# Seven low-weight subtractions of one product move from VectorE to GpSimd

**Trace summary.** One profiled execution on the slowest core, in us unless ns is written; L12 is line 12 of the kernel. 1 busy time (PEld: TensorE's weight loads), 2 busy tenths in 40 slices (PEclk: granted clock), 3 DMA queues, 4 the chain that ended last, 5 costly groups with the idle time before them and its releaser, 6 DMA issues.

```text
span 1740.2 us, 37287 instructions
## 1 busy us (share of the span) xinstructions
PE 1686.8 (97%) x13776; PEld 1594.9 (92%) x13776; DVE 1229.4 (71%) x2013; ACT 970.9 (56%) x1352; POOL 13.0 (1%) x20
## 2 busy tenths in 40 slices
PE   7999999999999999999999999999999999999997
PEld 7999999888999987569999999999999876799997
DVE  6887766587776687888776688776666665587764
ACT  4477744365775444206775446775455645477742
POOL 0000200000000000000000000000000000000000
PEclk9999999999999998999999999999999999999999
DMA  6577665433867554205666556667554432166662
GB/s 214 163 215 236 193 227 154 146 110 116 246 201 226 161 158 135 70 1 166 197 195 218 161 175 187 203 192 251 163 173 146 137 142 61 61 185 199 191 226 68
DMA packets 79547, 290.17 MB, mean 167 GB/s; under 512 B 9739, under 2 KB 12140, under 8 KB 79340
## 3 DMA queue, kind: packets, MB, share of 16 engines
q1 hardware_dynamic: 79468, 289.11, 53.1%
HBM read 288.03 MB, written 1.05 MB: 166 GB/s over the span
## 4 chain that ended last, share of the span: by engine, by line
PE 87%; DVE 9%; issue 2%; ACT 2%; DVEq 0%; DMA 0%; SPq 0%; ACTq 0%
PE bank L581 24%; PE bank L583 24%; PE bank L582 24%; DVE wlo L1553 2%; PE bank L869 2%; PE bank L856 1%; PE bank L810 1%; DVE conv_cv L1669 1%; PE bank L600 1%; PE bank L601 1%; PE bank L602 1%; PE bank L985 1%; DVE hy_z L1810 1%; PE bank L1081 1%; PE bank L1091 1%
## 5 line engine op out<-in xcount | busy, mean ns | idle before, releaser
L1185 ACT CAST whi<-raw 128x1024 fp32r<-128x1024 f32 (+1 forms) x490 | 539.2, 1102 | 330.0 <-PE bank L583 300.1
L581 PE MATMUL bank<-xq_h,whi 128*128 128x256 f32 x2384 | 664.1, 279 | 3.7 <-DVE wlo L1553 3.4
L583 PE MATMUL bank<-xq_l,whi 128*128 128x256 f32 x2384 | 657.7, 276 | 0.0
L582 PE MATMUL bank<-xq_h,wlo 128*128 128x256 f32 x2384 | 657.7, 276 | 0.0
L1553 DVE TENSOR_TENSOR wlo<-raw,whi 128x1024 fp32r<-128x1024 f32 (+1 forms) x491 | 629.9, 1283 | 6.3 <-ACT whi L1185 3.6
L581 PEld LDWEIGHTS bank<-xq_h,whi 128*128 128x128 f32 x2384 | 448.2, 188 | 14.1 <-issue 8.1
L582 PEld LDWEIGHTS bank<-xq_h,wlo 128*128 128x128 f32 x2384 | 448.1, 188 | 1.7 <-issue 1.7
L583 PEld LDWEIGHTS bank<-xq_l,whi 128*128 128x128 f32 x2384 | 448.0, 188 | 0.0
L583 PE MATMUL bank<-ffn_hl,whi 128*128 128x256 f32 x880 | 242.5, 276 | 0.0
L582 PE MATMUL bank<-ffn_hh,wlo 128*128 128x256 f32 x880 | 242.5, 276 | 0.0
L581 PE MATMUL bank<-ffn_hh,whi 128*128 128x256 f32 x880 | 242.4, 275 | 0.0
(11 more groups left out here) (342 smaller groups left out, 2379.7 us busy)
## 6 DMA issues: line engine op xcount, KB each, us to landing
raw<-in_w SPq DMA_DIRECT2D x414, 512.0 KB, 3.6
raw<-in_w SPq DMA_DIRECT2D x80, 704.0 KB, 4.1
att_bias<-in_bias SPq DMA_DIRECT2D x4, 512.0 KB, 5.5
hy_w<-in_filt_w SPq DMA_DIRECT2D x8, 256.0 KB, 5.5
hy_decay<-in_decay SPq DMA_DIRECT2D x4, 512.0 KB, 4.6
mla_uq<-in_uq SPq DMA_DIRECT2D x1, 1152.0 KB, 5.3
x<-in_xT SPq DMA_DIRECT2D x1, 1024.0 KB, 5.8
out<-x SPq DMA_DIRECT2D x8, 128.0 KB, 2.0
```

The source lines that it names most:

```text
L581: pe.matmul(ps, whi[:, slot, wc], hi[:, k, cols], start=first, stop=False)
L582: pe.matmul(ps, wlo[:, slot, wc], hi[:, k, cols], start=False, stop=False)
L583: mm = pe.matmul(ps, whi[:, slot, wc], lo[:, k, cols], start=False, stop=last)
L1185: nc.scalar.copy(slices(whi, p % RING, k, to), raw_slices(p % RING, k, to)).then_inc(panel_hi, 1)
```

**Old kernel.**

| | before |
|---|---|
| median of three (range), us | 1741.15 (1740.19 to 1745.28) |
| the profiled execution's own time, us | 1742.05 |
| its span, us | 1740.2 |
| PE / DVE / ACT / POOL busy, share of the span | 97% / 71% / 56% / 1% |
| granted TensorE clock, mean | 0.99 |
| GpSimd's mask adds, 128x256 f32, x16, mean of one (shortest to longest) | 797 ns (0.74 to 0.86 us) |
| long convolution's input product, us from the span's start | about 605 to 712 |

**Reference program.**

```python
def hyena_mixer(h, w_in, short_w, short_b, f_w1, f_b1, f_w2, f_b2, f_w3, f_freq, f_skip, w_out):
    v, x1, x2 = jnp.split(depthwise_conv3(h @ w_in, short_w, short_b), 3, axis=-1)
    h_freq = hyena_filters(seq, f_w1, f_b1, f_w2, f_b2, f_w3, f_freq)
    def long_conv(u, n):
        y = irfft(rfft(u, n=2 * seq) * h_freq[:, n], n=2 * seq)[:, :seq]
        return y + u * f_skip[n]
    z = x1 * long_conv(v, 0)
    z = x2 * long_conv(z, 1)
    return z @ w_out
```

**Change tried.** GpSimd gets, after its mask work, seven subtractions `wlo = raw - whi` of 128x1024 elements, for the panels of steps 5, 8, 11, 14, 16, 19 and 22 (panel numbers 3 higher). It waits for ScalarE's cast of the panel and counts up a semaphore of its own, `gpsimd_lo`. VectorE leaves its subtraction out in those steps. At the end of such a step, after the taps, it waits for GpSimd's count and writes one element with a memset that counts `panel_lo` up, so that the panels are still counted in order.

```diff
+GPSIMD_SPLITS = (5, 8, 11, 14, 16, 19, 22)
...
-    eps = sb("eps", [P, 2])
+    eps = sb("eps", [P, 3])
...
+    gpsimd_lo = sem("gpsimd_lo")
...
         mask_bias()
+        for step in GPSIMD_SPLITS:
+            p = PH["in2"].p0 + step + 3
+            pool.wait_ge(panel_hi, p + 1)
+            nc.gpsimd.tensor_tensor(wlo[:, p % RING, 0:K8 * P], raw[:, p % RING, 0:K8 * P],
+                                    whi[:, p % RING, 0:K8 * P].bitcast(F32), ALU.subtract).then_inc(gpsimd_lo, 1)
...
                 V.tensor_tensor(rz[:, 1:SEQ + 1], bank[(ph.b0 + j) % 4][:, 0:SEQ], rinv[:, A],
                                 ALU.mult).then_inc(bank_free, 1)
-                split_lo(ph, 0, i, j, k)
+                if i * 4 + j not in GPSIMD_SPLITS:
+                    split_lo(ph, 0, i, j, k)
 
                 dve.wait_ge(first_tap, TAPS["in2"] + j + 1 + 4 * i)
                 for t in (1, 2):
                     link(V.scalar_tensor_tensor(out=z, in0=rz[:, t:t + SEQ],
                                                 scalar=vec[:, bass.ds(VEC["c_conv"] + t * 24 + m, 1)], in1=z,
                                                 op0=ALU.mult, op1=ALU.add))
+                if i * 4 + j in GPSIMD_SPLITS:
+                    dve.wait_ge(gpsimd_lo, GPSIMD_SPLITS.index(i * 4 + j) + 1)
+                    V.memset(eps[0:1, 2:3], 0.0).then_inc(panel_lo, 1)
```

**Effect.** Slower: a run takes 0.51% more time than it did.

The changed kernel took 1749.56 us (median of 11 runs, 1748.27 to 1750.83), the kernel before 1741.06 us (11 runs): a ratio of 1.0051, 95% interval 1.0043 to 1.0058. The medians lie 8.5 us apart, the changed kernel being the slower. The range of the forecast ended at 1743.8 us.

A forecast was written before the change was run, and what follows sets the result against it. The kernel was taken as bound by TensorE (97% of the span), with VectorE nearly full beside it in the input product. Small gains and losses summed to within half a microsecond of zero: 1741.0 us, range 1738.0 to 1743.8.

The forecast's parts named there:

- VectorE's work counts only ahead of TensorE's two waits for the filter magnitudes, the other steps have room: Long convolution's input product: the change pays only where TensorE waits for VectorE, at magnitude waits of 1.19 and 3.62 us.
- The taps wait for ScalarE's first tap, so that hardly anything of the removed subtractions comes free: Listed steps: of 7.9 us taken off VectorE, 0.33 us comes free at step 5 and nothing at step 14.
- the forecast of +0.2 and -0.1 us: Net effect ahead of the decayed filters, memset included: step 5 about +0.2 us, step 14 about -0.1 us.
- The memset costs 0.1 us: Each listed step gains a one-element memset and its semaphore before the decayed filters, estimated at 0.1 us.
- GpSimd needs at most 3.4 us for a panel and nobody waits for it: GpSimd's subtraction of 1024 elements a partition: at most 3.4 us; step 14's panel ready by 660.9, before VectorE asks at 663.3.
- VectorE's own instructions beside those adds kept their length, so I expect no contention to speak of: Beside GpSimd's mask adds VectorE's instructions stayed at 0.42 us, so no contention to speak of was expected in the product.
- the way to the slower side: GpSimd's subtraction and VectorE slow each other, VectorE waits for GpSimd: some 7 us, 1748 us; slower by over 0.3%: 0.07.

**Why the prediction was wrong.**

The forecast was 1741.0 us, no change; the kernel took 1749.56 us, 8.5 us more. The cause is that a VectorE instruction with two SBUF inputs and a GpSimd subtraction, which reads SBUF, exclude each other. Each of the seven subtractions on GpSimd took 2.34 us or more, and while it ran, a VectorE instruction with two SBUF inputs stood still: a subtraction took 2.99 us instead of 1.22, the filter magnitudes 2.72 instead of 1.23, a pair of taps (additions of the short convolution) 2.68 to 3.07 instead of 1.00. The holds sum to 12.4 us on VectorE, where 8.5 us had been taken off it, and four of them stand in the two chains of work to the filter magnitudes for which TensorE waits: those waits grew from 1.19 and 3.62 us to 3.50 and 6.48. Shown by runs: with GpSimd's load cut to one element and all waits and memsets kept, 1740.28 us; with seven GpSimd subtractions on a buffer of their own added to the kernel before, for which nobody in the product waits, 1748.57 us against 1741.22; with memsets that only write in their place, and keep GpSimd busy for longer, 1740.66 us.

Step by step:

- **VectorE's work counts only ahead of TensorE's two waits for the filter magnitudes, the other steps have room: right in the main.** With only the four subtractions moved that run inside those two chains, TensorE's waits grew by 5.5 us and the kernel lost 8.4 us. With only the three others moved the waits for the magnitudes stayed as they were, but three other waits grew by 1.7 us in all (one of them, for the last output tile, is 3.3 us long before the change and was left out of the forecast), and the kernel lost 3.0 us. The room outside the chains was too small for holds of 1.7 to 2.1 us.
- **The taps wait for ScalarE's first tap, so that hardly anything of the removed subtractions comes free: right.** VectorE's step for output tile 5 was forecast to gain 0.2 us net. From its eviction to the decayed filters, the first link of the chain to the magnitudes, it took 2.50 us before (623.77 to 626.27), 2.22 us after (627.94 to 630.16), and 2.30 us with GpSimd's load taken out. In that last run TensorE's first wait was 0.98 us where it had been 1.19, and the second 3.70 where it had been 3.62: with GpSimd's load gone the forecast of +0.2 and -0.1 us holds. The seven removed subtractions were worth 0.9 us there, with an interval of 3.0 us gained to 0.3 us lost.
- **The memset costs 0.1 us: about right.** It takes 0.06 us. With GpSimd's load taken out, the step for tile 14 needed 2.69 us from eviction to decayed filters instead of 2.62.
- **GpSimd needs at most 3.4 us for a panel and nobody waits for it: right.** It took 2.34 us undisturbed and up to 2.72 when it started behind a VectorE instruction; VectorE never waited for its count.
- **"VectorE's own instructions beside those adds kept their length, so I expect no contention to speak of": this is the step that failed.** The sum had put the slowing of the two engines by each other at nothing; it measured 1.5 to 2.1 us for each of the seven subtractions. With GpSimd's load taken out the kernel took 1740.28 us, 0.7 us from the forecast. The VectorE instructions that I had looked at were not of the kind that is held, or had started first.

These are two places in the timeline of the kernel before where a mask add of GpSimd met VectorE:

```profile
204.49 0.74 POOL L1533 TENSOR_TENSOR att_bias<-att_bias,att_tab 128x256 f32<-128x256 f32 x1 [2.54 <-DVE wlo L1553]
205.00 0.42 DVE L1634 TENSOR_TENSOR gate<-bank,rinv 128x256 f32<-128x256 f32 x1 [0.59 <-PE bank L583]
...
206.48 0.42 DVE L1626 TENSOR_TENSOR ffn_hl<-hid,ffn_hh 128x256 f32 x1
```

The eviction at 205.00 started inside an add, but one of its inputs is in PSUM. The instruction at 206.48 has both inputs in SBUF, but it came first, and it was the add that started at 206.64 that was held: it took 0.86 us instead of 0.74. I took that 0.12 us for the full size of the contention; it was the end of a short instruction seen from the other side. The rest of that trace has nothing better to offer: all seven adds of 0.86 us started 0.16 us behind such a VectorE instruction, and in none of the sixteen did a VectorE instruction with two SBUF inputs start while the add ran.

The Trainium skill states this in SBUF — State Buffer, section "Who interferes with whom": a VectorE instruction with two SBUF inputs contends with a GpSimd instruction that reads SBUF, not with one that only writes, and whoever starts first keeps the shared ports for its whole instruction. The traces agree on all three points: 2.99 us instead of 1.22 beside a GpSimd subtraction, 1.22 us beside memsets, and GpSimd's 2.72 us instead of 1.89 where VectorE came first.

The prediction did name the way to the slower side, VectorE losing 1 us or more at each of seven steps for 1748 us, with a chance of 7 in 100. The mechanism was that one, and the holds were 1.5 to 2.1 us each; it was mistaken in that VectorE would then wait for GpSimd's result. That its 1748 us lies close to the measured 1749.56 is in part luck: the holds sum to more than the 7 us it had on the path, and only a part of them reached TensorE.

What stays open: TensorE's waits account for 7.2 of the 8.5 us, and for 5.5 of 8.4 us with only the four in the two chains moved. Most of the rest goes with TensorE's granted clock, which differs from run to run of one kernel. The table has the mean granted clock over a run and the mean time of the runs that had it; those of the kernel before were made beside the experiments, those of the change in its own comparison with it:

| | mean granted clock | runs | mean time, us |
|---|---|---|---|
| kernel before | 0.990 | 7 | 1742.7 |
| the change | 0.990 | 10 | 1749.4 |
| kernel before | 0.991 | 5 | 1741.3 |
| three subtractions outside the chains moved | 0.991 | 4 | 1742.6 |

At an equal granted clock the change costs 6.7 us and the three subtractions 1.3 us, near their waits of 7.2 and 1.7 us. The four runs with the four subtractions in the chains had 0.989 and a mean of 1749.7 us. The kernel before has no run there; halfway between its 1742.7 at 0.990 and its one run of 1745.1 at 0.988 is 1743.9, so about 5.8 us (estimate) for waits of 5.5. The granted clock of the median run was 0.990 with the change and 0.991 before. Whether the longer waits lower it is not shown by any run.

For the same reason one profile is weak evidence for a few microseconds. The profiled execution with GpSimd's load taken out has the waits of the kernel before (9.7 and 9.8 us), and yet its span is 3.7 us shorter (1736.5 and 1740.2): TensorE was busy for 1683.3 us instead of 1686.8 with the same 13776 matmuls, at a mean granted clock of 0.992 instead of 0.990.

**What to carry to other kernels.**

Before work goes from VectorE to GpSimd, list the VectorE instructions that will run beside it: those with two SBUF inputs stand still while a GpSimd instruction that reads SBUF runs (here 1.5 to 2.1 us each, for 1.22 us saved), those with one input in PSUM and one in SBUF do not (here 0.42 us as ever). GpSimd needed 1.9 times as long as VectorE for the same subtraction (2.34 against 1.22 us), so a transfer of this kind can be expected to pay only where VectorE has work with an input in PSUM, or a real gap, to put beside it; no run here tried one. And when a trace is to show that two engines don't disturb each other, look for an instruction of the same kind of inputs that starts inside the other's; one that started earlier, or that reads elsewhere, proves nothing. The other lesson is about the size: what came off VectorE was worth at most a few tenths of a microsecond at either wait, so there was little to win from the start.

**What the runs showed that I had not expected.**

- The hold runs in both directions and goes by who starts first: GpSimd's subtraction on its own buffer took 1.89 us where it started first, 2.72 us when VectorE's subtraction had started 0.24 us earlier.
- The profile counts the hold as busy time of the held engine: VectorE's busy time rose from 1229.4 to 1234.3 us although it did seven subtractions fewer. A stretched mean of a group (1546 ns for 1216) is what gives it away, not an idle gap.
- Three memsets of 128x1024 on GpSimd took 2.99 us, longer than a subtraction, and cost VectorE nothing.
- The costs of two parts of the change do not add up in the medians (8.4 and 3.0 us against 8.5 for both), but they do in TensorE's waits (5.5 and 1.7 against 7.2), and nearly so in the times of runs with an equal granted clock (about 5.8 and 1.3 against 6.7).
